# Half of the second one-hot rows on ScalarE, a fourth row group summed on VectorE, shorter picks: the expert part of an encoder block

## The edit

ScalarE makes the second one-hot rows of every odd q (`spread_j`), as relu(1 - |x - j|) in five instructions, where VectorE made them by one comparison; it writes them in `OJ[1]`. `XH` goes from 4 to 3, so the 16 rows of group 3 are summed by VectorE (`acc`) and need no diagonal. The early u products (`hid` by parts) are spread over group 3 in place of the last 28 rows of groups 2 and 3. The square and root of tile 3 on ScalarE stand ahead of row 3 of group 1 in place of row 0. In `pick` the candidates are 16 + 15 x 8 = 136 in place of 256, and `decode` maps their ranks back.

```diff
@@ -47,11 +47,13 @@
 PAIRS = NK // 2
 GB_ROWS = 8
 HALF = P // 2
-XH = 4
+XH = 3
+GATES_BY = 4
 AHEAD = 4
 HID_PARTS = 8
-HID_FROM, HID_TO = 2 * TOPK + 4, 4 * TOPK
-SWEEP_FROM = XH * TOPK
+HID_FROM, HID_TO = 3 * TOPK, GATES_BY * TOPK
+SHORT = TOPK + 8 * (TOPK - 1)
+SWEEP_FROM = GATES_BY * TOPK
 PICKS = [(2, 0), (2, 1), (1, 0), (1, 1), (2, 2), (2, 3), (1, 2), (2, 4), (1, 3), (2, 5), (1, 4), (2, 6), (1, 5), (2, 7),
          (1, 6), (1, 7)]
 QUERIES = [("c", 0), ("c", 1), ("ab", 0), ("ab", 1), ("c", 2), ("ab", 2), ("ab", 3), ("ab", 4), ("c", 3)] \
@@ -1014,6 +1016,7 @@
         PICKT = {2: sw(3 * P), 1: vw(3 * P)}
         RANKIJ = {2: VD[1][:, D + 384:D + 640].bitcast(U32), 1: vw(256).bitcast(U32)}
         RANKF = {2: VD[1][:, D + 640:D + 896], 1: vw(256)}
+        RANK8 = CAND[:, 0:P].rearrange("p (h k) -> p h k", k=TOPK)
         g_dram = g_spill.rearrange("p (f i t) -> p f i t", f=2, t=HALF)
 
         def tile_of(g):
@@ -1188,6 +1191,19 @@
                     act.wait_ge(sem("v_sum"), r + 1 - DN)
                 act.drain()
                 act_(DG[r % DN], ident, ACT.Copy, "diag", scale=WGT[g % 2][:, s:s + 1])
+
+            def spread_j(q):
+
+                t = DENSE[1] if q < 32 else DENSE[0]
+                if q % 32 == 1:
+                    act.wait_ge(*since("picked_t", 1 if q < 32 else 2))
+                if q >= 2:
+                    act.wait_ge(sem("g_mm"), q - 1)
+                for k in range(4):
+                    c = JP + 4 * (q % 32) + k
+                    nc.scalar.activation(OJ[1][:, k, :], iota_keys, ACT.Abs, scale=-1.0, bias=PICKT[t][:, c:c + 1])
+                act.drain()
+                act_(OJ[1], OJ[1], ACT.Relu, "oj", scale=-1.0, bias=1.0)
 
             def g_copy(q):
 
@@ -1245,10 +1261,11 @@
             for s in range(12, TOPK):
                 row_weight(0, s)
             act.wait_ge(sem("out_mm"), T)
-            rms(3)
-            root(3)
             for g in range(1, 2 * PH):
                 for s in range(TOPK):
+                    if (g, s) == (1, 3):
+                        rms(3)
+                        root(3)
                     row_weight(g, s)
                     if g < XH:
                         diag(g, s)
@@ -1268,6 +1285,7 @@
                         if s == 3:
                             picked_gates(1)
                     if 2 <= g < 4:
+                        spread_j(2 * (TOPK * (g - 2) + s) + 1)
                         g_copy(2 * (TOPK * (g - 2) + s))
                         g_copy(2 * (TOPK * (g - 2) + s) + 1)
                     if s == 6 and g + 1 < 2 * PH:
@@ -1331,7 +1349,9 @@
                 v.scalar_tensor_tensor(out=N2[t], in0=shape(H[:, t, :]), scalar=n2r[:, t:t + 1], in1=shape(LN2B),
                                        op0=ALU.mult, op1=ALU.mult).then_inc(sem("n2"), 1)
 
-            def sixteen(t, h, besti):
+            def sixteen(t, h, besti, short=False):
+
+
 
                 sc = SCORES[t][:, 256 * h:256 * (h + 1)]
                 half = lambda ap, w: ap[:, NK * w:NK * (w + 1)]
@@ -1350,16 +1370,23 @@
                 for w in range(2):
                     v.max_index(s8(TOPI, w, 1), s8(TOPS, w, 1), half(SC2, w))
                 c3 = lambda ap: ap.rearrange("p (i j) -> p i j", i=TOPK)
-                v.tensor_tensor(c3(CAND), over_cols(TOPS[:, 0:TOPK], TOPK), over_rows(TOPS[:, TOPK:2 * TOPK], TOPK), ALU.add)
-                v.drain()
-                v.max(BEST[:, 0:8], CAND)
-                v.drain()
-                v.match_replace(CAND2, BEST[:, 0:8], CAND, LOWEST)
-                v.max_index(besti[:, 0:8], BEST[:, 0:8], CAND)
-                v.drain()
-                v.max(BEST[:, 8:16], CAND2)
-                v.drain()
-                v.max_index(besti[:, 8:16], BEST[:, 8:16], CAND2)
+                if short:
+                    v.tensor_scalar(CAND[:, 0:TOPK], TOPS[:, TOPK:2 * TOPK], TOPS[:, 0:1], None, ALU.add)
+                    v.tensor_tensor(CAND[:, TOPK:SHORT].rearrange("p (i j) -> p i j", j=8), over_cols(TOPS[:, 1:TOPK], 8),
+                                    over_rows(TOPS[:, TOPK:TOPK + 8], TOPK - 1), ALU.add)
+                else:
+                    v.tensor_tensor(c3(CAND), over_cols(TOPS[:, 0:TOPK], TOPK), over_rows(TOPS[:, TOPK:2 * TOPK], TOPK),
+                                    ALU.add)
+                cand, cand2 = (ap[:, 0:SHORT if short else TOPK * TOPK] for ap in (CAND, CAND2))
+                v.drain()
+                v.max(BEST[:, 0:8], cand)
+                v.drain()
+                v.match_replace(cand2, BEST[:, 0:8], cand, LOWEST)
+                v.max_index(besti[:, 0:8], BEST[:, 0:8], cand)
+                v.drain()
+                v.max(BEST[:, 8:16], cand2)
+                v.drain()
+                v.max_index(besti[:, 8:16], BEST[:, 8:16], cand2)
 
             def top_experts(g):
 
@@ -1393,7 +1420,7 @@
             def pick(t, h):
 
                 dve.wait_ge(sem("scores"), QUERIES.index(("ab", h)) + 1)
-                sixteen(t, h, RANK[t][:, TOPK * h:TOPK * (h + 1)])
+                sixteen(t, h, RANK[t][:, TOPK * h:TOPK * (h + 1)], short=True)
                 v.tensor_copy(KEYF[t][:, 32 * h:32 * (h + 1)], TOPI)
                 ins = v.tensor_scalar(PICK[t][:, GP + TOPK * h:GP + TOPK * (h + 1)], BEST, BEST[:, 0:1], None,
                                       ALU.subtract)
@@ -1405,10 +1432,16 @@
 
                 ij = RANKIJ[t].rearrange("p (h w k) -> p h w k", w=2, k=TOPK)
                 rank = RANK[t].rearrange("p (h k) -> p h k", k=TOPK)
-                v.tensor_scalar(ij[:, :, 0, :], rank, 4, None, ALU.logical_shift_right)
-                v.tensor_scalar(ij[:, :, 1, :], rank, TOPK - 1, None, ALU.bitwise_and)
+                v.tensor_scalar(ij[:, :, 0, :], rank, 3, None, ALU.logical_shift_right)
+                v.tensor_scalar(ij[:, :, 1, :], rank, 7, None, ALU.bitwise_and)
                 v.drain()
                 v.tensor_copy(RANKF[t], RANKIJ[t])
+                v.drain()
+                ijf = RANKF[t].rearrange("p (h w k) -> p h w k", w=2, k=TOPK)
+                v.tensor_scalar(RANK8, ijf[:, :, 0, :], 1.0, 8.0, ALU.is_equal, ALU.mult)
+                v.drain()
+                v.tensor_tensor(ijf[:, :, 1, :], ijf[:, :, 1, :], RANK8, ALU.add)
+                v.tensor_scalar(ijf[:, :, 0, :], ijf[:, :, 0, :], 1.0, 0.0, ALU.subtract, ALU.max)
                 v.drain()
                 for hh in range(2):
                     o3 = DEC.rearrange("p (k j) -> p k j", j=TOPK)
@@ -1450,11 +1483,12 @@
                     dve.wait_ge(sem("g_mm"), q - 1)
                 for k in range(4):
                     c = 4 * (q % 32) + k
-                    v.tensor_scalar(OI[q % 2][:, k, :], iota_keys, PICKT[t][:, IP + c:IP + c + 1],
-                                    PICKT[t][:, GP + c:GP + c + 1], ALU.is_equal, ALU.mult)
-                c = JP + 4 * (q % 32)
-                v.tensor_tensor(OJ[q % 2], over_rows(iota_keys, 4), over_cols(PICKT[t][:, c:c + 4], NK), ALU.is_equal) \
-                    .then_inc(sem("oi"), 1)
+                    ins = v.tensor_scalar(OI[q % 2][:, k, :], iota_keys, PICKT[t][:, IP + c:IP + c + 1],
+                                          PICKT[t][:, GP + c:GP + c + 1], ALU.is_equal, ALU.mult)
+                if q % 2 == 0:
+                    c = JP + 4 * (q % 32)
+                    ins = v.tensor_tensor(OJ[0], over_rows(iota_keys, 4), over_cols(PICKT[t][:, c:c + 4], NK), ALU.is_equal)
+                ins.then_inc(sem("oi"), 1)
 
             def dot(g, s):
                 r = TOPK * g + s
@@ -1650,6 +1684,8 @@
             def g_tile(q):
 
                 pe.wait_ge(sem("oi"), q + 1)
+                if q % 2:
+                    pe.wait_ge(sem("oj"), (q + 1) // 2)
                 if q >= 2:
                     pe.wait_ge(sem("g_copy"), q - 1)
                 for k in range(4):
@@ -1722,7 +1758,7 @@
             score(3)
             project(3, 0, 16)
             pe.wait_ge(sem("h_sum"), 3)
-            for g in range(1, XH):
+            for g in range(1, GATES_BY):
                 for s in range(TOPK):
                     if g == 1:
                         if s:
@@ -1740,7 +1776,8 @@
                             pick_tp(1)
                     if 2 <= g < 4:
                         g_tile(2 * (TOPK * (g - 2) + s))
-                    v_sum(g, s)
+                    if g < XH:
+                        v_sum(g, s)
                     if 2 <= g < 4:
                         g_tile(2 * (TOPK * (g - 2) + s) + 1)
                     for part in parts_at(TOPK * g + s):
```

## The program it belongs to

```python
q = (xt @ w_q).reshape(T, PEER_HEADS, 2, PEER_HALF)            # 8 heads
scores = jnp.einsum('thpd,hpnd->thpn', q, sub_keys)            # 2 x 128 keys
s_top, i_top = lax.top_k(scores, PEER_TOPK)                    # 16 of each
cand = s_top[:, :, 0, :, None] + s_top[:, :, 1, None, :]       # 16 x 16 sums
cand_idx = i_top[:, :, 0, :, None] * PEER_NKEYS + i_top[:, :, 1, None, :]
f_s, f_i = lax.top_k(cand.reshape(T, PEER_HEADS, 256), PEER_TOPK)
experts = jnp.take_along_axis(cand_idx.reshape(T, PEER_HEADS, 256), f_i, axis=-1)
gates = jax.nn.softmax(f_s, axis=-1)
...
hid = jax.nn.gelu(einsum('td,ted->te', xc, u_tab[ec]), approximate=False)
out = einsum('te,ted->td', gc * hid, v_tab[ec])
```

## The kernel as it stood

| what | value |
|---|---|
| median of 3 runs | 1851.19 us (1846.96 to 1854.88) |
| the profiled execution's own time, and its span | 1853.4 us, 1851.6 us |
| busy share TensorE, VectorE, ScalarE, GpSimd | 91%, 65%, 25%, 23% |
| 1000 to 1100 us (sweep): TensorE busy, VectorE busy, DMA share | 100.00 us, 65.31 us, 0.98 |
| 757 to 862 us (about group 2): TensorE, VectorE, ScalarE busy | 89.39, 83.59, 52.48 us |
| 862 to 962 us (about group 3): TensorE, VectorE, ScalarE busy | 80.47, 79.70, 48.51 us |
| residual of tile 3 (L1318) starts; first `v_sum` (L1663) starts | 610.28 us; 616.67 us |
| ScalarE copy in `g_copy`, 128x512 (64 of them) | 1060 ns mean |
| ScalarE contiguous 128x512 copy from PSUM | 597 ns mean |
| ScalarE for one row: gelu, weight, diagonal | 0.20, 0.29, 0.40 us |
| VectorE MAX8 of 128x128; of 128x256 | 285 ns; 428 ns mean |
| VectorE, 128x256 sum of candidates (L1353) | 405 ns mean |

### One profiled run, no edit

How to read it: one execution, slowest core, us unless ns; L and a number is a source line. 1 busy time by engine, 2 the same in 40 slices (tenths; PEclk the granted TensorE clock), 3 DMA queues, 4 the chain that set the end, 5 groups by cost and what they waited for, 6 DMA issues and landing times.

```text
span 1851.6 us, 20420 instructions
## 1 busy us (share of the span) xinstructions
PE 1683.7 (91%) x7114; PEld 1146.5 (62%) x7114; DVE 1196.8 (65%) x2712; ACT 454.1 (25%) x1073; POOL 423.7 (23%) x400
## 2 busy tenths in 40 slices
PE   6999799998867698679689999999999999999994
PEld 3454587787535586656456666666666666666662
DVE  4623444533478799888786767667677666775665
ACT  3213122222131232255341122122211211221112
POOL 0000545435013011012121122322222222222221
PEclk9999799999989899889899999999999999999997
DMA  8000000003148233348579999999999999999996
GB/s 329 1 1 1 1 1 1 1 1 148 69 167 346 100 135 140 135 172 342 215 270 364 398 390 390 389 376 383 420 384 380 396 381 412 389 369 406 370 380 230
DMA packets 80552, 452.75 MB, mean 245 GB/s; under 512 B 7361, under 2 KB 12737, under 8 KB 38977
## 3 DMA queue, kind: packets, MB, share of 16 engines
q0 software_dynamic: 36992, 268.46, 36.8%
q1 hardware_dynamic: 43456, 182.98, 25.2%
HBM read 440.92 MB, written 10.49 MB: 244 GB/s over the span
## 4 chain that ended last, share of the span: by engine, by line
PE 31%; DMA 31%; DVE 21%; issue 9%; ACT 4%; POOL 2%; DVEq 1%; ACTq 0%; POOLq 0%; SPq 0%
DMA R<-in_uv_rows,SMALL 31%; DVE H L1489 6%; PE PS L762 4%; PE PS L1663 4%; PE PS L1623 3%; PE PS L909 3%; PE PS L917 2%; PE PS L921 2%; PE PS L1656 2%; DVE R L1463 2%; PE PS L790 1%; PE PS L772 1%; PE PS L738 1%; PE PS L1595 1%; ACT R1A L1128 1%
## 5 line engine op out<-in xcount | busy, mean ns | idle before, releaser
L1121 POOL DMA_INDIRECT R<-in_uv_rows,SMALL x256 | 280.2, 1095 | 1086.9 <-DVE H L1489 687.2
L1692 PE MATMUL PS<-R,R1B 128*128 128x512 f32 x1024 | 451.6, 594 | 7.7 <-DMA R<-in_peer_v 7.7
L1678 PE MATMUL PS<-MIXT,R 128*128 128x256 f32 x2048 | 456.5, 379 | 0.0
L1678 PEld LDWEIGHTS PS<-MIXT,R 128*128 128x128 f32 x2048 | 387.0, 190 | 77.2 <-issue 28.9
L1692 PEld LDWEIGHTS PS<-R,R1B 128*128 128x128 f32 x1024 | 195.1, 191 | 228.8 <-issue 216.4
L1489 DVE SCALAR_TENSOR_TENSOR H<-R,SMALL,H 128x1024 f32<-128x1024 f32 x208 | 266.5, 1281 | 4.2 <-ACT SMALL L1128 3.7
L1463 DVE CUSTOM_DVE_ANT_1 R<-R,MIXT 128x1024 f32<-128x1024 f32 x128 | 156.7, 1224 | 168.8 <-DMA R<-in_uv_rows,SMALL 168.4
L1175 ACT ACTIVATE SMALL<-SMALL 128x1 f32<-128x1 f32 x256 | 51.9, 203 | 750.3 <-DVE SMALL L1463 750.2
L1463 DVE CUSTOM_DVE_ANT_0 R<-R,R1B 128x1024 f32<-128x1024 f32 x128 | 156.3, 1222 | 101.6 <-DMA R<-in_uv_rows,SMALL 100.0
L1663 PE MATMUL PS<-R,MIXT 128*128 128x512 f32 x192 | 102.9, 663 | 41.6 <-ACT MIXT L1128 41.6
L1656 PEld LDWEIGHTS PS<-R 128*128 128x128 f32 x512 | 70.3, 201 | 51.6 <-DVE R L1456 34.0
(11 more groups left out here) (269 smaller groups left out, 1959.6 us busy)
## 6 DMA issues: line engine op xcount, KB each, us to landing
R<-in_u_keys SPq DMA_DIRECT2D x64, 1024.0 KB, 9.4
R<-in_peer_v SPq DMA_DIRECT2D x64, 1024.0 KB, 10.5
R1A<-in_peer_wq SPq DMA_DIRECT2D x2, 4096.0 KB, 21.0
g_spill<-R1A SPq DMA_DIRECT2D x2, 4096.0 KB, 17.1
CONST<-g_spill SPq DMA_DIRECT2D x16, 512.0 KB, 13.1
R1A<-in_w_in SPq DMA_DIRECT2D x4, 1152.0 KB, 9.6
R1A<-in_w_out SPq DMA_DIRECT2D x2, 2048.0 KB, 10.2
R<-in_uv_rows,SMALL POOLq DMA_INDIRECT x256, 9.0
```

The lines of the kernel that those rows point to most:

```text
L1121: pool.indirect_dma_start(ROW[r % RN], None, uv_rows, bass.IndirectOffsetOnAxis(ap=EXPERT[g % 3][:, s:s + 1], axis=0)) \
L1678: ins = mm(PS[:, 4 + n % 4, 2 * P * i:2 * P * (i + 1)], u[:, i, k, :], N2TD[:, k, :], start=k == 0, stop=k == KD - 1)
L1692: ins = mm(PS[:, 2 * c + half, :], w[:, i, c, :], vd[:, i, 512 * half:512 * half + 512], start=False, stop=n == PAIRS - 1 and i == 1)
```

## Measured

Faster: a run takes 1.1% less time than it did.

The changed kernel took 1832.56 us (median of 4 runs, 1830.91 to 1836.08) beside 1853.04 us for the kernel before (4 runs, 1846.96 to 1859.07). The ratio is 0.9892, 95% interval 0.9867 to 0.9917: 20 us less, between 15 and 25. The profiled execution took 1830.91 us, its span is 1829.1 us.

A forecast was written before the change was run, and what follows sets the result against it. The prediction took VectorE and the chain of TensorE and ScalarE to fill a step of groups 2 and 3, with ScalarE bounding group 2. Its terms, -16 + 5 + 0 = -11 us, gave 1840 us, range 1826 to 1856.

The forecast's parts named there:

- this part: Group 1, the first third: moved squares and short picks, less longer decoding, together give back about 16 us.
- The longer decoding: In the first third: it costs 2 us, set against 10 us gained by sixteen short picks.
- The stall at the third row: Group 1: VectorE may stand some 8 us there, since ScalarE reaches the squares only after a query product.
- Groups 2 and 3: The one-hot and sum steps: 5 us lost over sixteen steps in group 2, 0 counted in group 3.
- ScalarE's part: Group 2: five one-hot instructions take 2.0 to 2.2 us beside 3.1 us, so ScalarE bounds a step at about 5.2 us.
- The upper bound: Groups 2 and 3: each of ScalarE's four 128-column instructions takes at most 0.40 us.
- VectorE's row: Group 3: it loses a 0.68 us one-hot and gains a 1.28 us sum, 5.5 us a step.
- A shift of the sweep's start should reach the end nearly whole.: The sweep behind the changed part is untouched, so its earlier start should shorten the whole kernel by nearly as much.
- The strongest way to slower: ScalarE's half costs 2.7 us, a step 5.9 us, 32 us lost before slack; squares' wait halves first gain: about 1860 us.

## Looking back

### Why the prediction was right in direction and range, and which step of it failed

**The main cause.** The kernel became 20 us shorter (ratio 0.9892, 0.9867 to 0.9917) mainly because group 1 took 155.5 us in place of 170.8. The moved squares with the short picks, without the rest of the change, gave 14.8 of those 15.3 us, and a time 12.8 us (8 to 17) under that of the kernel before. The prediction had said 16 us for this part, from row waits that would vanish and some ten microseconds less of picking. This step held: VectorE's 7.3 us of waits for gathered rows went, and a row with a pick fell from 7.30 to 6.67 us. The longer decoding cost 0.5 us and not the 2 us that were set against it. The prediction did not say that the two edits need each other. The moved squares alone shortened the group by 7.1 us and the short picks alone by 2.8, of the some 10 us by which they cut VectorE's work. With the picks alone TensorE started its 9.5 us rows as late as before, after 615 us, and VectorE, now at 6.67 us a row, waited 13.4 us for row buffers in place of 7.3. With the squares moved too it waited for none.

**The stall at the third row did not come.** The prediction had VectorE stand some 8 us for the moved squares, as ScalarE comes to them only after a query product of TensorE. It stood 1.2 us, as it had before (1.3). TensorE began the first row's sum at 589.9 us where it had been 616.7, 27 us sooner and not 20, and was granted a clock of 1.00, the 2.4 GHz level, from 588 to 617 us, having had work from 586 us on without a gap. Before, it worked 3.58 us of that stretch, and the mean granted there was 0.64. The query product on which ScalarE's squares hang ended at 608.6 us, about when VectorE came to that row. First the sum of row 0 in the timeline of the changed kernel, then its chain of waits (start us, us, what), with the squares (L1131 on MIXT) right behind the query product (L1657) and one copy:

```profile
589.86 1.88 PE L1699 MATMUL PS<-R,MIXT 128*128 128x512 f32 x4
```

```profile
601.70 6.92 PE PS L1657 x32
608.65 0.60 ACT R1B L1131
609.25 1.14 ACT MIXT L1131 x2
```

**Groups 2 and 3 were mis-sized, and this is the step that failed.** The prediction counted 5 us lost in group 2 and nothing in group 3. Measured were 0.5 and 5.4 us won. Together these two terms were 11 us too long in the profile, while the time came out 7 us under the 1840 us of the forecast.

In group 2 ScalarE's part was put at 2.0 to 2.2 us and a row at 5.2 us. The four 128-column instructions took 1.26 us and the clamp 0.63; an ordinary row took 5.06 us where it had taken 4.90, so ScalarE does set it, as predicted, with 0.3 us of waiting for TensorE in it. But that pace holds for few of the sixteen rows. In rows 2 and 3 TensorE's queries set the pace (7.53 us each, in both kernels). Row 0 fell by 0.6 us, since VectorE fills it alone and had one one-hot less to make. Rows 1 and 5 fell by 1.3 and 0.6 us, but they fell as much in the kernel with only the moved squares and the short picks, where group 2 took 100.5 us beside 102.4. So the 0.5 us won hide 1.9 us that came from the first two edits. Beside 100.5 us the three kernels with the split (half of the one-hots of j on ScalarE) took 99.7 (group 3 summed on TensorE), 100.7 (u products at their old rows) and 101.9 us (all of the change): the split cost about 1.4 us at most, and these three differ among themselves by more than that. With all one-hots of j on VectorE group 2 took 102.1 us.

The Trainium skill, page "ScalarE: Activation LUTs", section "What ACT_TABLE_LOAD costs", puts an activation with a pointer bias at about 280 ns + 0.833 ns a column and says that consecutive ones overlap by about 93 ns. For 128 columns that is 387 ns; the trace has 386 ns, and starts about 0.29 us apart, so it agrees. The upper bound that the prediction took from the diagonal's row, 0.40 us each without overlap, was 0.3 us too high for four.

In group 3 VectorE's row was put at 5.5 us: a step of 4.9 us, less a one-hot of 0.68, plus a sum of 1.28. It took 4.99 us. The 4.9 us was the step of ScalarE and TensorE, and VectorE did not fill it. It waited 0.4 us for TensorE in such a row, as the timeline of VectorE in the kernel before shows:

```profile
937.71 1.22 DVE L1463 CUSTOM_DVE_ANT_0 R<-R,R1B 128x1024 f32<-128x1024 f32 x1
...
940.96 1.11 DVE L1453 TENSOR_SCALAR R<-CONST,R 128x128 f32<-128x128 f32 x4 [0.40 <-PE PS L1656]
...
942.60 1.22 DVE L1463 CUSTOM_DVE_ANT_0 R<-R,R1B 128x1024 f32<-128x1024 f32 x1
```

VectorE's own work in a row was 4.40 us, the length of the first row of groups 2 and 3, where it did not wait. From there the one-hot takes 0.60 us away and the sum adds 1.19, which gives 4.99. The row from the timeline of the changed kernel:

```profile
910.65 1.22 DVE L1497 CUSTOM_DVE_ANT_0 R<-R,R1B 128x1024 f32<-128x1024 f32 x1
...
911.80 0.08 DVE L1497 DVE_READ_ACCUMULATOR2_ANT SMALL<- 128x1 f32 x1
911.80 1.28 DVE L1523 SCALAR_TENSOR_TENSOR H<-R,SMALL,H 128x1024 f32<-128x1024 f32 x1
...
912.99 1.11 DVE L1486 TENSOR_SCALAR R<-CONST,R 128x128 f32<-128x128 f32 x4
...
914.02 0.68 DVE L1490 TENSOR_TENSOR R<-CONST,R 128x512 f32<-128x512 f32 x1
...
914.62 1.11 DVE L1486 TENSOR_SCALAR R<-CONST,R 128x128 f32<-128x128 f32 x4
...
915.65 1.22 DVE L1497 CUSTOM_DVE_ANT_0 R<-R,R1B 128x1024 f32<-128x1024 f32 x1
```

The durations add up to 5.48 us, but each instruction starts 0.07 to 0.09 us before the one ahead of it ends: 1.28 us is followed after 1.19, 1.11 after 1.03. Six such overlaps make the 5.00 us from 910.65 to 915.65.

Then the waits went. VectorE had waited 15.8 us in group 3 of the kernel before, 4.7 of them for one gathered row and 11.1 for TensorE. It waited 2.2 us in the changed one. Two rows hold more than the whole gain: row 3, with the wait for a gathered row, became 4.5 us shorter, and row 8, with the longest wait for TensorE, 4.1. The other fourteen together took 3.2 us more. First the kernel before, 860 to 958 us, then the changed kernel, 844 to 936 us:

```profile
DVE R L1453 <- PE PS L1656: 11.1, 13, 5.2
DVE R L1463 <- DMA R<-in_uv_rows,SMALL: 4.7, 1, 4.7
```

```profile
DVE R L1486 <- PE PS L1692: 2.0, 3, 0.9
DVE H L1523 <- ACT SMALL L1131: 0.2, 1, 0.2
```

Nearly half of the 11.1 us was one row: ScalarE loads two tables of 1.28 us for the exponential of the gates, and while TensorE's sum hung on ScalarE's diagonal this stopped all three engines (a row of 9.70 us). With VectorE summing, no diagonal is needed, and the row took 5.60 us. With the sums of group 3 put back on TensorE alone, the row took 9.48 us again and the group 96.2 us in place of 92.0. The Trainium skill, page "ScalarE: Activation LUTs", section "What ACT_TABLE_LOAD costs", gives 1283 ns for a load, which the trace confirms with 1283 ns; it adds a drain of about 1380 ns, and here the next instruction starts within 0.02 us of the load's end, so that the pair cost its 2.6 us and little more; the measurement decides.

The wait of 4.7 us for a row fell beside the second 4 MB write of the gate table. It went out at 863.9 us, 3.6 us into group 3, and the slowest of the rows gathered around it took 16.3 us to be there. In the changed kernel it goes out at 869.1 us, 25 us into the group, during the expert selection in which VectorE needs no row: the slowest row took 16.4 us there too, and nothing waited for it. With the u products put back to their old rows the write went out 4.8 us into the group and a wait of 2.5 us returned, so their place explains part of it.

**"A shift of the sweep's start should reach the end nearly whole."** In the two profiles of before and after it did: 21.6 us sooner at the sweep, 22.5 at the end. Part of that was chance. In the six other kernels this stretch took 881.4 to 897.1 us, beside 893.9 in the kernel before, so a single profile shows a shift at the end only to within some 12 us. With all one-hots of j on VectorE the sweep began 7.8 us later than in the changed kernel and the time was 1.5 us longer by the ratios; with the u products at their old rows it began 2.1 us later and the ratio was lower, not higher. The prediction took the sweep for constant, and it is not.

**The strongest way to slower** was that ScalarE's half costs 2.7 us a row, for a row of 5.9 us. It cost about 1.9, and rows of 5.06 and 4.99 us exclude it. All one-hots of j back on VectorE made group 3 7.4 us longer (99.4 us): the half on ScalarE pays there.

That 14.8 us of the 21.6 at the sweep's start come from group 1 is shown by edits made alone and together; the parts of group 3 are shown by taking single edits back. What of the parts beyond group 1 reaches the end of the kernel, and whether moving the u products was worth it, stays open: those kernels differ by less than their intervals.

### What to carry to other kernels

Where two engines hand each other buffers, shorten both: VectorE's work cut by 10 us won 2.8 us, TensorE's earlier start won 7.1, and the two together 14.8. Before adding to a step, look in the timeline whether the engine fills it: VectorE's 4.9 us held 0.4 of waiting, and that was free room. Read an engine's own length from start to start of its instructions; the sum of their times was 0.48 us too long in a row of 5.00. An operation that costs an engine more in busy time may still be the shorter one, where it takes a hand-over through two other engines off the path.

### What the runs showed of the hardware that was not expected

- VectorE's neighbouring instructions overlapped by 0.07 to 0.09 us, 0.48 us in a row of 5.00 us. ScalarE's four neighbouring instructions of 386 ns mean took 1.26 us together.
- The sweep scatters although its instructions are the same. With the squares alone moved, 12 runs lay between 1835.71 and 1862.12 us. TensorE's products take nearly all of it: its 1,024 v products took 450.0 to 452.6 us busy in all eight kernels. From the first sweep row to the end of the span it is 881.4 us (u products at their old rows) to 897.1 us (group 3 on TensorE), and of the seven changed variants the three longest (893.1 to 897.1 us) have 7.2 to 9.0 us of TensorE waiting for ScalarE, the four shorter 1.5 to 3.6. The kernel before does not fit: 893.9 us with none of it. First the waits of TensorE behind 936 us in the changed kernel, then behind 938 us with the u products at their old rows (L1714 is the u product, L1728 the v product):

```profile
PE PS L1714 <- ACT MIXT L1131: 8.0, 5, 4.0
PE PS L1728 <- DMA R<-in_peer_v: 5.1, 2, 2.9
```

```profile
PE PS L1728 <- DMA R<-in_peer_v: 6.3, 4, 2.7
PE PS L1714 <- ACT MIXT L1131: 1.5, 2, 1.1
```

These rows name 13.1 and 7.8 us, a difference of 5.3 out of the 11.7 us between the two; whether they are its cause was not tested.
